# Waits held by the instructions that need them, and the first loads in order of use, in a two-layer hybrid attention trunk on eight cores

### Which function is being tuned?

```python
h = x                                             # (16, 2048, 1024)
for i in range(2):
    z = rmsnorm(h, norm_mix[i]) @ w_in[i]         # columns: q_a k_a v_a gate_a | c_q c_kv k_rope gate_b
    o_a = chunked_relpos_attention(q_a, k_a, v_a, rel_bias[i])     # 8 heads of 64, band of 9 chunks of 64
    # latent attention: 4 heads, keys from c_kv (128), rotary key of 64 shared by the heads
    q = (rmsnorm(c_q, g_q) @ w_uq)                # 128 + 64 per head
    kv = (rmsnorm(c_kv, g_kv) @ w_ukv)
    q_rope, k_rope = apply_rope(...), apply_rope(k_rope_raw, cos, sin)
    o_b = block_causal_attention(q, kv, k_rope)
    h = h + concat(o_a * silu(gate_a), o_b * silu(gate_b)) @ w_out[i]
    h = h + (p[i] @ w_pe[i]) * sigmoid(rmsnorm(h) @ w_pg[i] + b_pg[i])
return rmsnorm(h, norm_final)
```

### What does the change do?

`emit` gives the first wait of each instruction to the instruction itself (`wait_op`), and leaves only the second and further ones in instructions of their own. At the start of the kernel: the first sequence's positions are asked for right after the parameters, the second's only once group 0 is normalised, and the second's sine tables get buffers of their own; all weight loads, the first too, are put behind the second load of x; the two small weights for `prep_wabs` land in a free slot of `CKT` and later in the order, and `prep_wabs` itself moves behind the gates of group 0; the inverse root-mean-squares of group 0 are spread by matmuls and not through memory. The scheduler gets another modelled rate for GpSimd's loads, a given size for four loads of x, and ranks for the streams R and Z.

```diff
--- before.py
+++ after.py
@@ -191,7 +191,7 @@
                 if o.key.startswith("d_r"):
                     end += 2.2
                 else:
-                    wire[e] = max(wire.get(e, 0.0), end) + o.size / (170e3 if e == "sp" else 220e3)
+                    wire[e] = max(wire.get(e, 0.0), end) + o.size / (170e3 if e == "sp" else 260e3)
                     end = wire[e] + 1.6
             o.start, o.end = t, end
             self._emit(o, ops)
@@ -276,11 +276,13 @@
 
                 def body(h, ops=ops):
                     for fn, waits, incd in ops:
-                        for (k, v) in waits:
+                        for (k, v) in (waits[1:] if fn is not None else waits):
                             h.wait_ge(sems[k], v)
                         if fn is None:
                             continue
                         ins = fn(h)
+                        if waits:
+                            ins.wait_op(sems[waits[0][0]], waits[0][1], "sem-ge")
                         if incd is not None:
                             ins.then_inc(sems[incd[0]], incd[1])
                 getattr(block, handles[e])(body)
@@ -391,8 +393,8 @@
     def MEMSET(ap, val, reads, writes, eng="pool"):
         S.op(eng, lambda h: h.memset(ap, val), reads=reads, writes=writes, cost=0.15 + fsize(ap) * 0.0006)
 
-    def dma(out, in_, reads, writes, key, eng="sp", **kw):
-        n = fsize(out) * list(out.ap)[0][1] * (2 if in_.dtype == BF16 else 4)
+    def dma(out, in_, reads, writes, key, eng="sp", size=0, **kw):
+        n = size or fsize(out) * list(out.ap)[0][1] * (2 if in_.dtype == BF16 else 4)
         S.op(eng, lambda h: h.dma_start(out=out, in_=in_, **kw), reads=reads, writes=writes, dma_key=key,
              cost=0.07 if eng == "sp" else 0.9, size=n)
 
@@ -556,6 +558,8 @@
         dma(par[:], par_d, [], [par_r], "d_par")
         TS(hbpg, hbpg, 0.5, ALU.mult, [par_r], [par_r])
         TS(cneg, cneg, -1.0, ALU.mult, [par_r], [par_r])
+        dma(MX[:, 0:2, :].rearrange("p a b -> p (a b)").bitcast(I32),
+            bass.AP(pos_d.tensor, pos_d[0, 0:1].offset, [[SL, 4], [0, 32], [1, SL]]), [], mx_r[0:2], "d_pos0")
         S.flag("init")
 
         rcrot = Rot(range(8))
@@ -594,21 +598,25 @@
                     f"d_in{w}{k}")
 
 
+        def absorb(l):
+            if l == 0:
+                return CKT[:, 3, :], CKT[:, 4, 0:512], [ckt_r[3], krt_r[3]], [ckt_r[4]]
+            return CS[:, 0, :].bitcast(BF16), CS[:, 1, 0:256].bitcast(BF16), [cs_r], [cs1_r]
+
         def load_w1(l, deps=()):
             S.at("W" if l == 0 else "V")
             S.need(*deps)
             order = list(range(T_CQ, T_GB + 4)) + list(range(T_VA, T_VA + 4)) + list(range(T_KA, T_KA + 4)) + \
                 list(range(T_QA, T_QA + 4)) + list(range(T_GA, T_GA + 4))
-            uq = CS[:, 0, :].bitcast(BF16)
-            uk = CS[:, 1, 0:256].bitcast(BF16)
-            gate = [xs_r[0]] if l == 0 else []
+            uq, uk, uq_r, uk_r = absorb(l)
+            gate = [xs_r[2]] if l == 0 else []
             for i in range(0, NTILE, 2):
                 a = order[i]
-                dma(W1[:, a:a + 2, :], w_in_d[l, :, a:a + 2, :], gate if i else [], W1_r[a:a + 2],
+                dma(W1[:, a:a + 2, :], w_in_d[l, :, a:a + 2, :], gate, W1_r[a:a + 2],
                     f"d_w1_{a}", eng="pool")
-                if i == 2:
-                    dma(uq, w_qn_d[l].rearrange("p h d -> p (h d)"), gate, [cs_r], "d_uq", eng="pool")
-                    dma(uk, w_uk_d[l].rearrange("p h d -> p (h d)"), gate, [cs1_r], "d_uk", eng="pool")
+                if i == (6 if l == 0 else 2):
+                    dma(uq, w_qn_d[l].rearrange("p h d -> p (h d)"), gate, uq_r, "d_uq", eng="pool")
+                    dma(uk, w_uk_d[l].rearrange("p h d -> p (h d)"), gate, uk_r, "d_uk", eng="pool")
                     dma(wqr[:, :, :], w_qr_d[l], gate, [wqr_r], "d_qr", eng="pool")
             if l > 0:
                 S.need(f"T_{l - 1}_7")
@@ -616,13 +624,12 @@
             S.flag(f"W{l}")
 
         def prep_wabs(l, banks):
-            uq = CS[:, 0, :].bitcast(BF16)
-            uk = CS[:, 1, 0:256].bitcast(BF16)
+            uq, uk, uq_r, uk_r = absorb(l)
             for kc in range(2):
                 bk = banks[kc]
                 for hh in range(4):
                     mm(PS[bk][:, hh * 128:(hh + 1) * 128], uq[:, hh * 256 + kc * 128:hh * 256 + (kc + 1) * 128],
-                       uk[:, hh * 128:(hh + 1) * 128], True, True, [cs_r, cs1_r], [PR[bk]], hh == 3)
+                       uk[:, hh * 128:(hh + 1) * 128], True, True, uq_r + uk_r, [PR[bk]], hh == 3)
                 COPY(wabs[:, kc, :], PS[bk], [PR[bk]], [wabs_r])
 
 
@@ -646,25 +653,26 @@
 
         def prep_rope():
             S.at("R")
-            R1, R2, R3, R4_ = mx_r[2:6], pt_r[0:2], onb_r, mx_r[6:8]
+            R1, R2 = mx_r[2:6], pt_r[0:2]
             MXf = MX[:, :, :].rearrange("p a b -> p (a b)")
             posb = [MXf[:, 0:1024].bitcast(I32), PTB[:, 1024:2048].bitcast(I32)]
             posr = [mx_r[0:2], pt_r[2:4]]
             ang = MXf[:, 1024:3072].bitcast(F32)
             ki = PTB[:, 0:1024].bitcast(I32)
             kf = PTB[:, 0:1024].bitcast(F32)
-            tab = ONB[:, :].bitcast(F32)
-            neg = MXf[:, 3072:4096].bitcast(F32)
+            tabs = [(ONB[:, :].bitcast(F32), MXf[:, 3072:4096].bitcast(F32), onb_r, mx_r[6:8]),
+                    (CKTf[:, 0:2048].bitcast(F32), CKTf[:, 2048:3072].bitcast(F32), ckt_r[0:2] + krt_r[0:2], [ckt_r[2], krt_r[2]])]
             a0, a1 = ang[:, 0:512], ang[:, 512:1024]
-            S.at("X")
-            for s in range(2):
-                dma(posb[s], bass.AP(pos_d.tensor, pos_d[s, 0:1].offset, [[SL, 4], [0, 32], [1, SL]]), [], posr[s], f"d_pos{s}")
             S.at("R")
             for s in range(2):
                 pos, R0 = posb[s], posr[s]
+                tab, neg, R3, R4_ = tabs[s]
+                if s == 1:
+                    S.need("hb_0_0")
+                    dma(pos, bass.AP(pos_d.tensor, pos_d[s, 0:1].offset, [[SL, 4], [0, 32], [1, SL]]), [], R0, "d_pos1")
                 if s == 0:
                     S.need("init")
-                TS(a0, pos, invf[:, 0:1], ALU.mult, R0 + [par_r], R1, half=True)
+                TS(a0, pos, invf[:, 0:1], ALU.mult, R0 + [par_r] + (hb_r[0][7:8] if s else []), R1, half=True)
                 TS(ki, a0, float(1 / (2 * np.pi)), ALU.mult, R1, R2, half=True)
                 STT(a0, ki, -TWO_PI_HI, a0, ALU.mult, ALU.add, R1 + R2, R1)
                 STT(a0, ki, -TWO_PI_LO, a0, ALU.mult, ALU.add, R1 + R2, R1)
@@ -717,7 +725,7 @@
                     if n == 0 and c4 % 2 == 0:
                         xb = (XS if half == 0 else HB)[:, half * 4096 + c4 * 1024:half * 4096 + (c4 + 2) * 1024].bitcast(F32)
                         dma(xb, x_d[s, t, :, c:c + 2, :].rearrange("p c t -> p (c t)"), [],
-                            xs_r[c4:c4 + 2] if half == 0 else hb_r[1][c4 * 2:c4 * 2 + 4], f"d_xp{half}{c4}")
+                            xs_r[c4:c4 + 2] if half == 0 else hb_r[1][c4 * 2:c4 * 2 + 4], f"d_xp{half}{c4}", size=300000)
                     elif n > 0 and half == 0:
                         dma(xa, x_d[s, t, :, c, :], [W1_r[T_QA + 2]] if n == 1 else [], xr, f"d_xs{c4}" if half == 0 else f"d_xh{c4}")
             if n == 0:
@@ -814,8 +822,6 @@
                 S.need(f"S1r_{l}_{n - 1}")
             if l == 0:
                 S.need(f"rope{n}")
-                if n == 0:
-                    S.need("wabs0")
             elif n == 0:
                 S.need(f"wabs{l}")
             dma(CS[:, 0, :], bass.AP(rope_d.tensor, rope_d[n, 0:1, 0:1].offset, [[0, 4], [SL, 32], [1, SL]]), rope_dr[n][0:1], [cs_r],
@@ -832,8 +838,9 @@
             S.need(f"hb_{l}_{n}")
             if n == 0:
                 S.need(f"W{l}")
-                prep_wabs(l, (0, 1))
-                S.flag(f"wabs{l}")
+                if l > 0:
+                    prep_wabs(l, (0, 1))
+                    S.flag(f"wabs{l}")
 
             for i in range(2):
                 bk = PB.next()
@@ -856,10 +863,22 @@
                 mm(PS[bk][:, 4 + j:5 + j], sqs[2][0][:, j * 128:(j + 1) * 128], ones_b[:, 0:1], True, True,
                    [sqs[2][1], const_r], [PR[bk]], True)
             k = rstd_tail(8, PS[bk], PR[bk], ((4, 1.0 / 256), (4, 1.0 / 128)), False)
-            rows_via(rcs[:, k, :], [rcs_r[k]], 8, bk, [(scf(7), [sc_r[7]]), (RB[:, 1, :], [rb_r[1]])])
+            if l == 0 and n == 0:
+                TT(rcs[:, k, :], rcs[:, k, :], nhalf[:, :], ALU.pow, [rcs_r[k], const_r], [rcs_r[k]], eng="pool")
+            else:
+                rows_via(rcs[:, k, :], [rcs_r[k]], 8, bk, [(scf(7), [sc_r[7]]), (RB[:, 1, :], [rb_r[1]])])
             gate(T_GB + 1, 1 + b, 1)
             gate(T_GB + 2, 1 + b, 2)
             gate(T_GB + 3, 1 + b, 3)
+            if l == 0 and n == 0:
+                bk = PB.next()
+                bcast(rcs[:, k, 0:4], rcs_r[k], 4, bk)
```

(8 more changed lines are left out.)

### What did one profiled run look like?

One profiled execution on the slowest core, in us unless ns is written; L12 is line 12 of the kernel. 1 busy time (PEld: TensorE's weight loads), 2 busy tenths in 40 slices (PEclk: granted clock), 3 DMA queues, 4 the chain that ended last, 5 costly groups with the idle time before them and its releaser, 6 DMA issues.

```text
span 2331.0 us, 46139 instructions; the slowest of 8 cores (2315.2 to 2331.0 us)
## 1 busy us (share of the span) xinstructions
PE 2090.2 (90%) x14518; PEld 1018.2 (44%) x14518; DVE 1247.1 (54%) x2629; ACT 1274.1 (55%) x2332; POOL 176.3 (8%) x504
## 2 busy tenths in 40 slices
PE   3489899999988999999989899999988999999996
PEld 1134445454443445444433444545444454544443
DVE  4245636444563443655574664544466454367777
ACT  2244647574464657666643463738336375755554
POOL 4000000000010010000020000000000000000000
PEclk9799999999999999999999999999999999999998
DMA  8442212212222255555441210201012224434422
GB/s 163 101 138 84 80 49 78 65 49 69 70 65 55 54 103 161 182 164 157 123 157 48 65 56 24 67 26 53 26 64 56 46 67 102 146 112 138 159 87 78
DMA packets 108586, 208.95 MB, mean 90 GB/s; under 512 B 12228, under 2 KB 29376, under 8 KB 105792
## 3 DMA queue, kind: packets, MB, share of 16 engines
q1 hardware_dynamic: 99424, 178.21, 24.1%
q0 software_dynamic: 8928, 27.79, 7.5%
HBM read 181.71 MB, written 52.03 MB: 100 GB/s over the span
## 4 chain that ended last, share of the span: by engine, by line
PE 74%; DVE 8%; issue 6%; DMA 5%; ACT 5%; SPq 2%; POOL 1%; DVEq 0%; ACTq 0%; POOLq 0%
PE psa L351 71%; ACT sb_pt L363 3%; DMA sb_xs<-x 2%; SPq L396 2%; PE psa L359 2%; PE psa L355 1%; DVE sb_pt L382 1%; POOL sb_rwc L369 1%; DVE sb_sc L369 1%; ACT sb_onb L363 1%; DVE sb_mx L382 1%; DMA rows<-sb_rwo 1%; DMA sb_hb<-w_out 1%; DVE sb_hb L382 1%; DVE sb_pt L369 1%
## 5 line engine op out<-in xcount | busy, mean ns | idle before, releaser
L363 ACT ACTIVATE sb_pt<-psa 128x512 bf16<-128x512 f32 (+3 forms) x1248 | 654.0, 549 | 187.6 <-PE psa L351 153.2
L351 PE MATMUL psa<-sb_hb,sb_w 128*128 128x512 bf16 x2560 | 625.0, 383 | 41.2 <-DVE sb_sg L382 22.5
L351 PEld LDWEIGHTS psa<-sb_hb,sb_w 128*128 128x128 bf16 x2560 | 240.6, 98 | 307.0 <-issue 82.3
L351 PE MATMUL psa<-sb_qb,sb_ckt 128*128 128x512 bf16 (+3 forms) x1280 | 349.0, 348 | 10.6 <-ACT sb_pt L363 5.3
L351 PE MATMUL psa<-sb_qa,sb_ka 128*128 128x256 bf16 (+3 forms) x896 | 224.7, 301 | 27.4 <-ACT sb_pt L363 18.7
L351 PE MATMUL psa<-sb_ckvt,sb_pt 128*128 128x129 bf16 x2176 | 241.7, 221 | 3.0 <-POOL sb_pt L392 2.1
L369 DVE TENSOR_TENSOR sb_pt<-sb_pt,sb_eb 128x384 bf16<-128x384 bf16 (+2 forms) x608 | 172.3, 293 | 133.2 <-ACT sb_pt L363 127.3
L351 PEld LDWEIGHTS psa<-sb_ckvt,sb_pt 128*128 128x128 bf16 x2176 | 164.2, 98 | 88.9 <-issue 11.8
L351 PE MATMUL psa<-sb_w,sb_hb 128*128 128x512 bf16 x768 | 183.7, 385 | 12.4 <-DVE sb_sc L369 10.9
L351 PE MATMUL psa<-sb_va,sb_pt 128*128 128x65 bf16 x2240 | 157.7, 195 | 15.7 <-DVE sb_pt L369 5.7
L351 PEld LDWEIGHTS psa<-sb_va,sb_pt 128*128 128x128 bf16 x2240 | 117.5, 98 | 119.0 <-issue 99.3
(11 more groups left out here) (148 smaller groups left out, 2626.3 us busy)
## 6 DMA issues: line engine op xcount, KB each, us to landing
sb_xs<-x SPq DMA_DIRECT2D x112, 256.0 KB, 3.7
mixd<-sb_mx SPq DMA_DIRECT2D x128, 128.0 KB, 1.9
sb_xs<-h SPq DMA_DIRECT2D x56, 256.0 KB, 3.2
sb_w<-w_in POOLq DMA_DIRECT2D x24, 512.0 KB, 8.9
sb_rb<-rows SPq DMA_DIRECT2D x39, 256.0 KB, 4.1
sb_cs<-ropes SPq DMA_DIRECT2D x32, 256.0 KB
sb_w<-h SPq DMA_DIRECT2D x32, 256.0 KB, 3.8
y<-sb_w SPq DMA_DIRECT2D x32, 256.0 KB, 2.3
```

The lines of the kernel that those rows point to most:

```text
L351: S.op("pe", lambda h: h.matmul(out, lhsT=lhsT, rhs=rhs, start=start, stop=stop, skip_group_check=skip), reads=reads, writes=writes, inc=l ...
L363: S.op("act", lambda h: h.activation(out=out, in_=in_, func=func, **kw), reads=reads, writes=writes, cost=c)
```

### How long did it take before?

| | before |
|---|---|
| time, median of 3 runs | 2368.64 us (2340.49 to 2545.62) |
| time of the profiled execution | 2332.51 us |
| its span on the slowest core | 2331.0 us |
| TensorE (PE) busy | 2090.2 us (90%), 14518 matmuls |
| ScalarE (ACT) busy | 1274.1 us (55%) |
| VectorE (DVE) busy | 1247.1 us (54%) |
| instructions | 46139 |
| chain that ended last | PE 74%, DVE 8%, issue 6%, DMA 5%, ACT 5% |

### What was expected?

TensorE was taken to bound the kernel nearly everywhere; 32 us from the start and 25 us from the waits, together 57 us off times between 2332 and 2369 us, gave 2290 us, range 2240 to 2338.

### Faster or slower?

The edit saved 4.7% of the run time.

| | before | after |
|---|---|---|
| time, median | 2354.56 us (2330.84 to 2545.62) | 2229.55 us (2217.54 to 2258.87) |
| ratio | | 0.9529 (95% interval 0.9424 to 0.9633) |
| span of the profiled core | 2331.0 us | 2257.3 us |
| instructions | 46139 | 37195 |
| separate wait instructions on TensorE / ScalarE / VectorE | 3330 / 2441 / 3194 | 183 / 267 / 697 |

The counts of wait instructions are those of semaphore instructions in the trace. In some executions the cores of a die run at a lower granted clock for a time, as in the profiled one after (0.951 against 0.974 before on the cores shown, 0.79 from 2000 us on), and ratios compare only executions that this did not lengthen, so that a ratio need not be the quotient of two medians.

A forecast was written before the change was run, and what follows sets the result against it.

The forecast's parts named there:

- The waits: After 180 us, all engine hand-overs: instruction-held waits save the wake-up-to-issue step, a sixth of TensorE's 148 us idle, 25 us.
- TensorE's queue already hides the separate waits: Steady part: separate waits cost nothing there; with a weight-bound start, 2335 us, within 2% (chance 0.30).
- The start: First 140 us: rotated-key wait 21 us, clock 4 us and loads of x 7 us, together 32 us.
- I take the whole 21 us as gone: Start, group 0: TensorE's longest wait, 21.0 us on the rotated key, disappears with the round trip through memory.
- the forecast's counter-case: Start stays bound by the weights' transfers, only some 15 us come off; with hidden waits 2335 us, within 2% (chance 0.30).
- The 7 us for the loads of x: Start: loads of x no longer share queues with first weights and second positions; estimated 7 us.
- The 4 us forecast from a clock that no longer falls: Start: without the pause at 60 to 80 us, 11.85 us of work at clock 0.63 would take 7.5 us.
- A worse static order: Whole kernel: the new static schedule interleaves the streams worse, costing more than the gains; slower, chance 0.04.

### Why was the prediction right in direction and too small?

The main cause of the measured outcome is that each instruction holds its own wait. With that alone the kernel took 2234.62 us against 2342.83, a ratio of 0.9556, where the whole change gave 0.9529 (2229.55 us; 2290 was forecast, with 2240 as the low end of the range). With the new start and the new static order alone it took 2327.47 us, 0.9936.

**The waits: 25 us forecast, about 104 us measured** (4.44% of 2342.83). This is the term that was mis-sized. The forecast took 148 us of idle TensorE after the first 180 us (the 7% idle of 180 to 500 us, carried on to the end), called them many short waits, and put a sixth of them down as the gain, an estimate that no row showed. The mechanism, a shorter step from wake-up to start, was right; both the time that is lost and the part that comes back were too small:

- The idle time is not all that TensorE loses. The profile gives a 128x512 matmul 376 to 379 ns, but successive ones start about 215 ns apart, so that a matmul can start up to about 160 ns late without any idle time to be seen. Two lines of the kernel before show it (duration ns min/median/max, first and last start; then, from the timeline, two matmuls in 0.59 us):

```profile
L351 PE MATMUL psa<-sb_hb,sb_w x2560: 376/379/634, 42.4 to 1982.1; 128*128 128x512 bf16 x197
230.76 0.59 PE L351 MATMUL psa<-sb_qb,sb_ckt 128*128 128x512 bf16 x2
```

Counted from start to start instead (the distance to the matmul before it, less the usual distance for that shape where nothing is waited for), some 1,370 matmuls behind a wait started over 20 ns late and within 140 ns of the semaphore's update, and lost 320 us after the first 180; some 720 of them, with 64 us, show no idle time in the profile at all. In the run with held waits and harmless extra ones (2236.98 us; its trace has all 14518 matmuls, while that of held waits alone lacks 271) it was some 1,050 matmuls and 215 us. The difference, 105 us, matches the measured gain. The stretch from 180 us to the end, before and in that run, shows the same (busy us of PE and so on, as above):

```profile
180.00:2331.00 2151.00, 1993.20 (x13978) 974.40 (x13975) 1174.50 (x2483) 1219.57 (x2227) 146.79 (x451) 0.98 0.30 86
180.00:2236.63 2056.63, 1942.66 (x13925) 967.75 (x13922) 1161.79 (x2464) 1204.58 (x2210) 146.36 (x448) 0.98 0.32 89
```

It became 94 us shorter. TensorE's idle time fell by only 44 us (from 158 to 114 by these two lines, from 148 to 105 counted between its matmuls), and its busy time by 50 us with nearly the same work: what reads as busy held waiting too.
- A separate wait costs more than was granted to it. From the update of the semaphore to the start of the instruction it took 135 ns on TensorE and takes 47 when the instruction holds the wait; 83 and 23 or 24 on ScalarE, 93 or 94 and 24 on VectorE. The forecast counted TensorE's idle time only. With waits held on TensorE alone the kernel took 0.983 of the time (0.9745 to 0.9912), with waits held on all engines but TensorE 0.972 (0.9696 to 0.9753): by these ratios more than half came from the engines that TensorE waits for, none of which is busy for more than 55% of the span.

The Trainium skill describes this in Perfetto Trace Analysis, Per-engine timelines: an engine's instruction goes into a wait queue and leaves the sequencer free to decode the next one, while an instruction of the sequencer alone waits in the sequencer, which decodes the next only afterwards. The traces agree on TensorE, with 135 against 47 ns, and on ScalarE and VectorE; GpSimd, with 108 ns both ways behind ScalarE and VectorE, did not follow.

**The rival "TensorE's queue already hides the separate waits": half true.** A wait whose value is met when the queue comes to it is hidden: with some 8,900 such waits added the kernel took 2236.98 us, 0.954, as without them. A wait that blocks is not.

**The start: 32 us forecast, about 15 us measured** (10 to 20 by the interval). The step that failed is "I take the whole 21 us as gone", the longest wait of TensorE, on the rotated key. The round trip through memory of the root-mean-square row behind it did go, but a wait of 23.2 us took the place of the one of 21.0, since VectorE's first write of keys to `CKT` had to wait for the stores of the second sine tables that had been put into the same slot. With these tables in other buffers that wait was gone too, and a third of 20.3 us stood there, for a load of rope rows that landed at 72.7 us. From 40 to 60 us the DMA engines are full before the change, after it, with the new start alone and with the other buffers (shares of 1.03 or 1.04, of which 0.91 to 0.93 are the weights), the last weights land at 72 to 74 us in all four, and what SyncE issued from some 42 us on lands only at 73 to 78 us. TensorE does 2.6 us of work from 60 to 80 us after the change, about as before (2.4). So the forecast's counter-case, that the start stays bound by the weights' transfers and only some 15 us come off, described the start well. The 7 us for the loads of x did come at the loads: the first four landed at 13.1 to 17.3 us and not at 19.3 to 23.1. The first projection, for which other parts of the new start count too, began at 26.2 us (28.1 with the new start alone) and not at 42.4; but only 9 us of that were left at the first attention exponential with the new start alone. Whether the weights, if held back behind the rope rows, would shorten the start was not tried.

**The granted clock.** The 4 us forecast from a clock that no longer falls rested on the pause going away. The pause stayed. In it, from 60 to 80 us, the granted clock was 0.50 (before: 0.69), the lower of its two levels, 1.2 GHz; from 80 to 100 us it was 0.87 (before: 0.63), with 16.0 us of work against 11.9. Over the first 180 us the mean was 0.88 against 0.87, so that no gain from the clock is to be seen.

**A worse static order** was named as the way to slower, and did not show: the order of work changes together with the start, and the run with both is 0.6% faster. What the order alone does was not measured.

What stays open: 1,370 late matmuls times the 88 ns that each hand-over to TensorE became shorter would be 120 us, and holding waits on TensorE alone gave about 40 (1.7% of 2342.83; counted from start to start, the loss fell from 320 to about 265 us, and as far with waits held on the other engines alone). What swallows the rest, the next wait on ScalarE or VectorE being the obvious guess, was not isolated.

### What carries over to other kernels?

Let instructions hold the wait that blocks; a wait in front that is met anyway can stay where it is. To size the gain, count hand-overs between engines on every engine of the loop and look at the start-to-start distance of matmuls, since their modelled ends hid delays of up to about 160 ns here. Before counting a wait as removed, look for the one that ends next behind it: here three of 20 to 24 us stood one behind the other, and the last weights landed at 72 to 74 us whichever of them was there.

### What was not expected of the hardware?

- GpSimd's own operations did not start sooner where ScalarE or VectorE released them: a median of 108 or 109 ns from the semaphore's update with separate waits and 108 with held ones. Behind TensorE their median fell from 529 to 286 ns, on some 30 cases each.
- Some 8,900 wait instructions that do not block were free to within the interval of the runs (0.9539 of the time with them, 0.9556 without), on five queues together.
- With the DMA engines full (shares of 1.05 and 1.03), a load of 256 KB was on the chain for 37.90 us; another load of 256 KB, in the kernel before and from 77.57 us on (share of 0.13 from 80 to 100 us), took 3.53 us.
